# Which engine makes the low parts of the weights: a decoder layer in split float32 on eight cores

## The chip, the cores and the metric

The kernel runs on all 8 cores of one Trainium2 chip. Each core computes 64 of the 512 rows of the output and gets the whole stream of weights; no core talks to another. The metric is the device time of the slowest core in microseconds: the median of three runs, lower is better.

## The reference

One layer of a decoder in float32, width 1024, 512 tokens and 256 memory tokens. Three groups of heads (4 forgetting, 4 differential, 8 dilated; 64 wide) attend in parallel. Then come the output projection and a norm, cross-attention with 4 heads of 256 into the memory and a second norm, and a gated feed-forward of width 2816 with a causal convolution of width 3 and a third norm.

```python
DIL_CONFIGS = ((128, 1), (512, 4), (2048, 16))
def reference(x, mem, w_in, b_f, ..., w_o, ln1_g, ln1_b, w_mq, w_mkv, w_mo, ln2_g, ln2_b, w_up, conv_w, conv_b, w_down, ...):
        h = x @ w_in[l]
        fq, fk, fv, ff, dq, dk, dv, cq, ck, cv = jnp.split(h, split_points, axis=-1)
        fox_out = fox_attention(heads(fq, FOX_HEADS), heads(fk, FOX_HEADS), heads(fv, FOX_HEADS), ff, b_f[l])
        ...
        diff_out = diff_attention(dq.reshape(B, S, DIFF_HEADS, 2, DIFF_QK_DIM), ...)
        dil_out = dilated_mixture_attention(heads(cq, DIL_HEADS), heads(ck, DIL_HEADS), heads(cv, DIL_HEADS), dil_slopes)
        mix = jnp.concatenate([fox_out, diff_out, dil_out], axis=2).reshape(B, S, MIX_W) @ w_o[l]
        x = layer_norm(ALPHA * x + mix, ln1_g[l], ln1_b[l])
        x = layer_norm(ALPHA * x + memory_cross_attention(x, mem, w_mq[l], w_mkv[l], w_mo[l]), ln2_g[l], ln2_b[l])
        x = layer_norm(ALPHA * x + conv_glu_ffn(x, w_up[l], conv_w[l], conv_b[l], w_down[l]), ln3_g[l], ln3_b[l])
    return x
```

## The kernel before

**Split products.** A float32 product is made from three products in the faster format fp32r: high x high, low x high, high x low. For each strip of weights (128 x 1024, 512 KB) ScalarE rounds the high part (round_strip, L1099), and an engine subtracts it from the strip to get the low part (split_low, L1424 on VectorE, L598 on GpSimd). TensorE waits for the low part before it uses the strip (parts_wait). The strips are numbered in the order of their use: 24 early ones (k, v, q), then wo (FIRST_WO, 8), mq (8), mv (8), mo (8), then up and down of the feed-forward. mk and half of the up strips are used as they are. low_by_vector(n) says which engine makes the low part of strip n. From wo on there are eight places for parts (first six), taken in turn; a low part may be written when PART_FREE[n] strips have been used.

**Loads.** SP issues the loads in the order of the strips into 13 ring slots and 8 further ones. Each load waits until the low part of the strip that was in its slot has been made. The wait names the engine that makes it.

**The order.** Each engine has its own list of instructions, written out in the program, and semaphores between them. Around the change it is this:

- The attention runs in slots. In slot s the lists of TensorE hold the products of some strip, weigh_values of one head (L789), turn of the next (L770, it transposes the probabilities, which norm has scaled), and scores of a later one (L755). VectorE does score (L1546, bias and maximum out of PSUM), norm (L1554 and L1556), keep_output (L1572, L1578: high and low part of two heads' output), and low parts between them. ScalarE does the exponentials (L1176), keep_probs (L1183) and round_strip.
- HALVES is 16, so slots 16 to 19 are the last. In them TensorE has wo0 to wo5; wo6, weigh_values(15) and wo7 (L723) follow. VectorE's last keep_output comes behind the slots, then the first norm.
- layer_norm (L1624 to L1632): the sum with the residual and its statistics for each half, then the centring, two instructions. TensorE turns the rows in turn_norm (L844). gain_and_split applies the gain (L1640) and makes the low part in_lo (L1648) by pairs of tiles. The projection mq follows.
- Memory stage: TensorE carries the queries back through mk (L890), scores (L901), weighs the memory (weigh_memory, L934), applies mv (L950). VectorE makes the low part of every weighted tile (low_weighted, L1692), of which TensorE may be three ahead. Between divide(1), keep_turned(1) and the second half's low_weighted VectorE has the call split_lows(FIRST_MV + 5, FIRST_MO + 2).
- TensorE issues a few products of no use (warm_up, L688) ahead of each norm's turns.

GpSimd makes the low parts for which low_by_vector is false: six early ones and three at the start of the second group of values, then of wo the strips 5 and 7, of mq all but 2 and 7, of mv and mo the odd ones; 16 from wo on.

Of the kernel before, what the change touches and what calls it, by code (L numbers as in the profile page):

```python
# [103 lines left out]
N_SPLIT = len(SPLIT_UNITS)  # L104
# [4 lines left out]
def split_index(kind, n):  # L109
    return SPLIT_OF[UNIT_AT[kind, n]]  # L110
# [3 lines left out]
N_EARLY = split_index("wo", 0)  # L114
FIRST_WO, FIRST_MQ, FIRST_MV, FIRST_MO = [split_index(kind, 0) for kind in ("wo", "mq", "mv", "mo")]
FIRST_UP = sum(1 for u in SPLIT_UNITS if u < UNIT_AT["up", 0])
VALUES_END = [split_index("v", 3) + 1, split_index("v", 7) + 1]
PARTS = 4
# [28 lines left out]
def low_by_vector(n):  # L147

    if n < N_EARLY:
        return n < 2 or UNITS[SPLIT_UNITS[n]][0] == "q" or n >= GROUP_B + PARTS - 1  # L150
    if n < FIRST_MQ:
        return n < FIRST_WO + PARTS or n % 2 == 0
    if n < FIRST_MV:
        return n in (FIRST_MQ + 2, FIRST_MQ + 7)
    if n < FIRST_UP:
        return n % 2 == 0
    return True


# [50 lines left out]

AHEAD_ACT = {0: range(FIRST_WO + 4, FIRST_MQ), 1: range(FIRST_MQ, FIRST_MQ + 2)}


# [13 lines left out]
def is_fox(s):  # L229
    return ORDER[s] < FOX  # L230
# [4 lines left out]
HALVES = 2 * (N_EARLY - GROUP_B)  # L235
# [3 lines left out]
def score_step(slot):  # L239

    if slot < STEPS_A:
        return slot
    return slot - 2 if STEPS_A <= slot - 2 < HEADS else None
# [34 lines left out]
def build_layer(nc, stream, x_window, x_query, mem_rows, mem_cols, params, tables, last_norm, gate_sums, out):  # L278
# [8 lines left out]
    with ctx:  # L287
# [216 lines left out]
        def slot(u):  # L504
            s = SLOT[u]
            if s < RING:
                return ring[:, s, :]
            if s < RING + EXTRA:
                return extra[:, s - RING, :]
            rows, half = divmod(s - RING - EXTRA, 2)  # L510
            return (prob_rows, forget_rows)[rows][:, half * STRIP:(half + 1) * STRIP]

        def part(hi, n):

            p = PART_AT[n]
            for first, high, low in [(SCORED_PARTS, w_hi_last, w_lo_last), (PARTS, w_hi_more, w_lo_more),
                                     (0, w_hi, w_lo)]:
                if p >= first:
                    return (high if hi else low)[:, p - first, :]
# [64 lines left out]
        @block.gpsimd  # L584
        def _(pool):

            pool.memset(ident[:, :], 0.0).then_inc(zeroed, 1)
            pool.wait_ge(zeroed, 1)
            pool.affine_select(out=ident[:, :], in_=ident[:, :], compare_op=ALU.not_equal, fill=1.0, base=0,
                               pattern=[[-1, P]], channel_multiplier=1).then_inc(ident_made, 1)  # L590

            def split_low(n):

                u = SPLIT_UNITS[n]
                pool.wait_ge(part_hi, n + 1)
                if PART_FREE[n] > 0:
                    pool.wait_ge(split_used, PART_FREE[n])
                pool.tensor_tensor(part(False, n), slot(u), part(True, n).bitcast(F32),  # L598
                                   ALU.subtract).then_inc(part_lo_pool, 1)

            def make_bias(s):

                dst = bias[:, s % 4, :]
                if s == 0:
                    pool.wait_ge(tables_loaded, 16)
                if is_fox(s):
                    h = ORDER[s]
                    pool.wait_ge(forget_q_ready, 1)
                    pool.wait_ge(forget_k_ready, 16)
                    pool.tensor_scalar(dst, tab[:, 1, :], forget_q[:, h:h + 1], 1.0, ALU.add, ALU.mult)\  # L610
                        .then_inc(bias_scaled, 1)
                    pool.wait_ge(bias_scaled, s + 1)
                    pool.tensor_tensor(dst, dst, forget_k[:, h, :], ALU.subtract).then_inc(bias_made, 1)
                    return
                pool.tensor_scalar(dst, tab[:, 0, :], -DIFF_SLOPES[ORDER[s] - FOX], 1.0, ALU.mult, ALU.mult).then_inc(bias_scaled, 1)
                pool.wait_ge(bias_scaled, s + 1)
                pool.tensor_tensor(dst, dst, tab[:, 1, :], ALU.add).then_inc(bias_made, 1)

            for n in range(2, VALUES_END[0]):
                split_low(n)  # L620
                if n < 4:
                    make_bias(n - 2)
            make_bias(2)
            make_bias(3)
            for n in range(GROUP_B, GROUP_B + PARTS - 1):
                split_low(n)
            for n in range(N_EARLY, N_SPLIT):
                if not low_by_vector(n):
                    split_low(n)
        @block.tensor  # L630
        def _(pe):
            def forget_logits(t, k):
# [452 lines left out]
        def _(act):  # L1085
# [8 lines left out]
            def round_strip(n):  # L1094
                u = SPLIT_UNITS[n]
                act.wait_ge(slot_loaded[SLOT[u]], 16 * LOADS[u])
                if PART_FREE[n] > 0:
                    act.wait_ge(split_used, PART_FREE[n])
                act.activation(part(True, n), slot(u), ACT.Copy).then_inc(part_hi, 1)  # L1099
# [7 lines left out]
            def keep_values(g):  # L1107
                act.wait_ge(split_used, VALUES_END[g])
                for tok in (0, 2):
                    act.activation(v_tok[:, tok, 512 * g:512 * (g + 1)], ps[:, tok, :], ACT.Copy)\  # L1110
                        .then_inc(v_evac_act, 1)
# [86 lines left out]
            for slot_n in range(SLOTS):  # L1198
# [7 lines left out]
                if slot_n % 2 == 1 and slot_n < HALVES:  # L1206
# [3 lines left out]
                    elif slot_n == HALVES // 2 - 1:  # L1210
                        keep_values(1)
                for n in AHEAD_ACT.get(slot_n - HALVES, []):
                    round_strip(n)
# [189 lines left out]
        def _(vec):  # L1403
# [15 lines left out]
            def split_low(n):  # L1419
                u = SPLIT_UNITS[n]  # L1420
                vec.wait_ge(part_hi, n + 1)
                if PART_FREE[n] > 0:
                    vec.wait_ge(split_used, PART_FREE[n])
                vec.tensor_tensor(part(False, n), slot(u), part(True, n).bitcast(F32), ALU.subtract)\  # L1424
                    .then_inc(part_lo_vec, 1)
# [46 lines left out]
            def low_keys(j):  # L1472
                vec.wait_ge(k_hi_done, j + 1)
                kt = key_tile(j)
                vec.tensor_tensor(k_lo[:, kt, :], ps[:, j % 4, :], k_hi[:, kt, :].bitcast(F32), ALU.subtract)\  # L1475
                   .then_inc(k_evac, 1)
# [112 lines left out]
            for slot_n in range(SLOTS):  # L1589
                if slot_n in (10, 12, 14, 16):  # L1590
                    low_keys(slot_n // 2 - 1)
                if slot_n == HALVES:
                    split_low(FIRST_WO + 3)
                if slot_n >= 1 and score_step(slot_n - 1) is not None:
                    score(score_step(slot_n - 1))
                s = turn_step(slot_n)
                if s is not None:
                    norm(s)
                    if s >= 3 and s % 2 == 1:
                        keep_output((s - 3) // 2)  # L1600
                if slot_n >= 1 and score_step(slot_n - 1) is not None and 4 <= score_step(slot_n - 1) + 3 < HEADS:
                    make_bias(score_step(slot_n - 1) + 3)
                if slot_n % 2 == 0 and slot_n < HALVES and GROUP_B + PARTS - 1 + slot_n // 2 < N_EARLY:
                    split_low(GROUP_B + PARTS - 1 + slot_n // 2)
                if s is not None and s - 1 in RMS_STEPS:
                    scale_output(RMS_STEPS.index(s - 1))
                if slot_n == HALVES // 2 - 1:
                    keep_values(1)
                if slot_n in (10, 12, 14):
                    split_low(FIRST_WO + (slot_n - 10) // 2)  # L1610
                elif slot_n in (HALVES, HALVES + 1):
                    split_low(FIRST_WO + 4 + 2 * (slot_n - HALVES))
            keep_output(PAIRS - 1)
            split_low(FIRST_MQ + 2)

            def layer_norm(n, res, banks, half_done, last):

# [33 lines left out]
            def gain_and_split(n):  # L1651
                gain_pair(n, 0)
                gain_pair(n, 1)
                for c in range(KT // 2):
                    low_pair(n, c)
                    if c < 2:
                        gain_pair(n, c + 2)

            vec.wait_ge(xq_loaded, 16)
            layer_norm(0, xq_tok, WO_BANKS, (wo_half_done, 1), split_index("wo", 7))  # L1660
            split_low(FIRST_MQ + 7)
            gain_and_split(0)

            vec.wait_ge(x1_turned, 1)
            for h in range(2):
# [35 lines left out]

            def split_lows(first, end):
                for n in range(first, end):
                    if low_by_vector(n):
                        split_low(n)

            split_lows(FIRST_MV, FIRST_MV + 4)
            keep_scores(0)
# [234 lines left out]
```

## Time and profile before

| | us |
|---|---|
| median of 3 runs (lowest, highest) | 355.29 (355.07, 355.43) |
| the profiled execution, its own time | 354.62 |
| its span, slowest core (all cores) | 352.7 (350.8 to 352.7) |
| TensorE busy | 331.5 (94%) |
| VectorE busy | 218.2 (62%) |
| ScalarE busy | 186.2 (53%) |
| GpSimd busy | 75.8 (21%) |

The profile is of one execution, on the slowest core, core 3. Times in its rows are microseconds from the span's start. Matmuls are pipelined: the next starts before the one before it has ended, so starts tell the pace. A busy share is an average over all stages. The 1.9 us between the span and the execution's time lie before the first and behind the last instruction.

### The profile page before, as it was taken

What the parts mean: (1) busy time and instruction counts of PE and PEld (TensorE: products, weight loads), DVE (VectorE), ACT (ScalarE), POOL (GpSimd) and SP (SyncE); (2) the same over time, 40 slices, a digit from 0 to 9 for tenths busy, and PEclk for the clock granted to TensorE, in tenths of its full rate; (3) what the DMA queues carried; (4) which work ended last, traced back from release to release, by engine and by line L of the source; (5) the groups of instructions that cost most, each with busy time, mean ns of one, the idle gap of its engine ahead of it and who ended that gap; (6) DMA issues with size and microseconds to landing.
All of it is one profiled execution on the core that took longest, in us unless ns stands there. A gap on an engine that the chain in (4) does not pass through costs nothing.

```text
span 352.7 us, 4845 instructions; the slowest of 8 cores (350.8 to 352.7 us)
## 1 busy us (share of the span) xinstructions
PE 331.5 (94%) x1725; PEld 229.8 (65%) x1725; DVE 218.2 (62%) x426; ACT 186.2 (53%) x339; POOL 75.8 (21%) x39
## 2 busy tenths in 40 slices
PE   5999999999999999979699999799989999999991
PEld 4777877666677677547459999777534555555550
DVE  3741433667585475796702247674987787778876
ACT  4633413854444353737115558451886777777770
POOL 0049605340000000387501325190000000000000
PEclk9699999999999999998899999899999999999998
DMA  7999954692000313579984691999699999998001
GB/s 200 308 291 345 328 185 174 207 288 104 0 0 2 119 61 119 165 228 302 326 293 139 222 322 45 333 249 315 194 324 313 333 342 341 308 323 311 3 0 30
DMA packets 21094, 74.87 MB, mean 212 GB/s; under 512 B 2373, under 2 KB 2501, under 8 KB 20685
## 3 DMA queue, kind: packets, MB, share of 16 engines
q1 hardware_dynamic: 20618, 71.40, 62.9%
q10 hardware_dynamic: 453, 3.17, 2.9%
q8 instruction: 13, 0.21, 0.2%
q14 instruction: 10, 0.08, 0.1%
HBM read 74.29 MB, written 0.27 MB: 211 GB/s over the span
## 4 chain that ended last, share of the span: by engine, by line
PE 80%; DVE 10%; ACT 4%; issue 3%; DMA 2%; SPq 0%; DVEq 0%; ACTq 0%
PE ps L662 13%; PE ps L723 12%; PE ps L680 12%; PE ps L1006 9%; PE ps L1022 8%; PE ps L890 4%; PE ps L755 4%; PE ps L789 3%; PE ps L950 2%; DVE w_lo L1424 2%; PE ps L934 2%; PE ps L901 2%; PE ps L1054 2%; PE ps L1048 2%; PE ps L770 2%
## 5 line engine op out<-in xcount | busy, mean ns | idle before, releaser
L1099 ACT ACTIVATE w_hi<-ring 128x1024 fp32r<-128x1024 f32 x49 | 50.9, 1054 | 34.6 <-PE ps L662 13.3
L1424 DVE TENSOR_TENSOR w_lo<-ring,w_hi 128x1024 fp32r<-128x1024 f32 x33 | 48.1, 1475 | 8.6 <-ACT w_hi L1099 8.6
L598 POOL TENSOR_TENSOR w_lo<-ring,w_hi 128x1024 fp32r<-128x1024 f32 x16 | 43.0, 2704 | 32.9 <-ACT w_hi L1099 32.9
L662 PE MATMUL ps<-x_hi,w_hi 128*128 128x512 f32 x64 | 27.3, 426 | 2.9 <-DVE x_lo L1442 2.9
L598 POOL TENSOR_TENSOR w_lo_more<-ring,w_hi_more 128x1024 fp32r<-128x1024 f32 x4 | 10.1, 2517 | 85.2 <-ACT w_hi_more L1099 85.2
L1176 ACT ACTIVATE prob_rows<-prob_rows,neg_max 66x512 f32<-66x512 f32 x20 | 14.4, 722 | 23.2 <-DVE neg_max L1546 23.2
L1006 PE MATMUL ps<-ring,tab_rows 128*66 128x512 f32 x56 | 26.4, 593 | 0.0
L662 PE MATMUL ps<-x_lo,w_hi 128*128 128x512 f32 x64 | 26.2, 409 | 0.0
L662 PE MATMUL ps<-x_hi,w_lo 128*128 128x512 f32 x64 | 25.9, 405 | 0.0
L680 PE MATMUL ps<-w_hi,x_hi 128*128 128x512 f32 x64 | 25.9, 405 | 0.0
L680 PE MATMUL ps<-w_hi,x_lo 128*128 128x512 f32 x64 | 24.9, 390 | 0.0
L680 PE MATMUL ps<-w_lo,x_hi 128*128 128x512 f32 x64 | 24.9, 390 | 0.0
L1424 DVE TENSOR_TENSOR w_lo_more<-ring,w_hi_more 128x1024 fp32r<-128x1024 f32 x12 | 15.7, 1316 | 10.8 <-ACT w_hi_more L1099 10.8
L1475 DVE TENSOR_TENSOR k_lo<-ps,k_hi 128x512 fp32r<-128x512 f32 x8 | 5.5, 692 | 26.9 <-ACT k_hi L1105 26.9
L1546 DVE CUSTOM_DVE_ANT_0 prob_rows<-ps,bias_rows 66x512 f32<-66x512 f32 x20 | 13.4, 683 | 11.7 <-issue 10.4
L1344 ACT ACTIVATE bias_rows<-ps,cols 128x64 f32<-128x64 f32 x44 | 15.3, 402 | 9.6 <-PE ps L1033 9.5
L662 PEld LDWEIGHTS ps<-x_hi,w_hi 128*128 128x128 f32 x64 | 12.7, 198 | 9.6 <-issue 3.1
L1099 ACT ACTIVATE w_hi_more<-ring 128x1024 fp32r<-128x1024 f32 x16 | 16.5, 1048 | 0.0
L680 PEld LDWEIGHTS ps<-w_hi,x_hi 128*128 128x128 f32 x64 | 12.0, 188 | 5.3 <-issue 2.9
L662 PEld LDWEIGHTS ps<-x_hi,w_lo 128*128 128x128 f32 x64 | 12.7, 199 | 2.9
L662 PEld LDWEIGHTS ps<-x_lo,w_hi 128*128 128x128 f32 x64 | 12.7, 199 | 2.5
L680 PEld LDWEIGHTS ps<-w_hi,x_lo 128*128 128x128 f32 x64 | 12.0, 188 | 2.6
(249 smaller groups left out, 774.4 us busy)
## 6 DMA issues: line engine op xcount, KB each, us to landing
ring<-stream SPq DMA_DIRECT2D x97, 512.0 KB, 10.3
extra<-stream SPq DMA_DIRECT2D x18, 512.0 KB, 10.6
forget_rows<-stream SPq DMA_DIRECT2D x7, 512.0 KB, 11.5
prob_rows<-stream SPq DMA_DIRECT2D x6, 512.0 KB, 10.8
x_raw<-x_window SPq DMA_DIRECT2D x8, 256.0 KB, 6.7
ring<-stream SPq DMA_DIRECT2D x4, 256.0 KB, 7.0
mem_t<-mem_cols ACTq DMA_DIRECT2D x1, 1024.0 KB, 10.7
mem_tok<-mem_rows ACTq DMA_DIRECT2D x1, 1024.0 KB, 14.9
```

Of the source, the lines that this page charges most:

```text
L598: pool.tensor_tensor(part(False, n), slot(u), part(True, n).bitcast(F32), ALU.subtract).then_inc(part_lo_pool, 1)
L662: mm = pe.matmul(ps[:, bank, :], w[:, rows], x[:, k, :], start=(k == 0 and t == 0), stop=(k == KT - 1 and t == 2))
L680: mm = pe.matmul(ps[:, tok, :], x[:, 2 * q + k, ts], w[:, cs], start=(q == 0 and k == 0 and t == 0), stop=(q == 3 and k == 1 and t == 2))
L723: mm = pe.matmul(ps[0:NQ, banks[h], :], x[:, n, :], w[:, cs], start=(n == 0 and t == 0), stop=(n == KT - 1 and t == 2))
L755: mm = pe.matmul(ps[0:NQ, S_BANK[m], :], q[rows, kt, :], k[rows, kt, :], start=(t == 0), stop=(t == 2))
L890: mm = pe.matmul(ps[:, MEMQ_BANKS[j % 2], h * NQ:h * NQ + WIDE], slot(u)[:, c:c + P], act_flat[:, f * NQ:f * NQ + WIDE], start=(k == 0), s ...
L1006: mm = pe.matmul(ps[0:NQ, UP_BANKS[i % 2], :], x1[:, k, :], slot(u)[:, cs], start=(k == 0), stop=(k == KT - 1))
L1022: mm = pe.matmul(ps[0:NQ, UP_BANKS[i % 2], :], x[:, k, :], w[:, cs], start=(k == 0 and t == 0), stop=(k == KT - 1 and t == 2))
L1099: act.activation(part(True, n), slot(u), ACT.Copy).then_inc(part_hi, 1)
L1176: act.activation(row, row, ACT.Exp, bias=neg_max[:, m:m + 1], scale=-1.0, accum_out=den[:, m:m + 1]).then_inc(exp_done, 1)
L1344: ins = act.activation(conv[:, i % 2, j, :], ps[:, UP_T_BANKS[g][i % 2], j % 2 * NQ + HALO:(j % 2 + 1) * NQ], ACT.Identity, bias=col(COL_C ...
L1424: vec.tensor_tensor(part(False, n), slot(u), part(True, n).bitcast(F32), ALU.subtract)\
```

## The change

low_by_vector loses its rules for the strips from wo on, so it is true for all of them. GpSimd's list ends behind the three low parts of the early values. VectorE gets the 16 low parts at these places: in slots 16 to 19 by the new table AHEAD_VEC (wo4, wo5; wo6, wo7; mq0; mq1, mq2), mq3 and mq4 behind the last keep_output, mq5 ahead of the first norm's gains, mq6 and mq7 behind gain_and_split, and those of mv and mo inside the calls of split_lows that were there. No other engine's list changes; the waits for low parts, of TensorE and of SP, now name VectorE.

```diff
@@ -148,12 +148,6 @@
 
     if n < N_EARLY:
         return n < 2 or UNITS[SPLIT_UNITS[n]][0] == "q" or n >= GROUP_B + PARTS - 1
-    if n < FIRST_MQ:
-        return n < FIRST_WO + PARTS or n % 2 == 0
-    if n < FIRST_MV:
-        return n in (FIRST_MQ + 2, FIRST_MQ + 7)
-    if n < FIRST_UP:
-        return n % 2 == 0
     return True
 
 
@@ -210,6 +204,8 @@
 
 
 
+AHEAD_VEC = {0: (FIRST_WO + 4, FIRST_WO + 5), 1: (FIRST_WO + 6, FIRST_WO + 7), 2: (FIRST_MQ,),
+             3: (FIRST_MQ + 1, FIRST_MQ + 2)}
 AHEAD_ACT = {0: range(FIRST_WO + 4, FIRST_MQ), 1: range(FIRST_MQ, FIRST_MQ + 2)}
 
 
@@ -624,9 +620,6 @@
             make_bias(3)
             for n in range(GROUP_B, GROUP_B + PARTS - 1):
                 split_low(n)
-            for n in range(N_EARLY, N_SPLIT):
-                if not low_by_vector(n):
-                    split_low(n)
         @block.tensor
         def _(pe):
             def forget_logits(t, k):
@@ -1608,10 +1601,11 @@
                     keep_values(1)
                 if slot_n in (10, 12, 14):
                     split_low(FIRST_WO + (slot_n - 10) // 2)
-                elif slot_n in (HALVES, HALVES + 1):
-                    split_low(FIRST_WO + 4 + 2 * (slot_n - HALVES))
+                for n in AHEAD_VEC.get(slot_n - HALVES, []):
+                    split_low(n)
             keep_output(PAIRS - 1)
-            split_low(FIRST_MQ + 2)
+            for n in (FIRST_MQ + 3, FIRST_MQ + 4):
+                split_low(n)
 
             def layer_norm(n, res, banks, half_done, last):
 
@@ -1658,8 +1652,10 @@
 
             vec.wait_ge(xq_loaded, 16)
             layer_norm(0, xq_tok, WO_BANKS, (wo_half_done, 1), split_index("wo", 7))
-            split_low(FIRST_MQ + 7)
+            split_low(FIRST_MQ + 5)
             gain_and_split(0)
+            for n in (FIRST_MQ + 6, FIRST_MQ + 7):
+                split_low(n)
 
             vec.wait_ge(x1_turned, 1)
             for h in range(2):
@@ -1701,8 +1697,7 @@
 
             def split_lows(first, end):
                 for n in range(first, end):
-                    if low_by_vector(n):
-                        split_low(n)
+                    split_low(n)
 
             split_lows(FIRST_MV, FIRST_MV + 4)
             keep_scores(0)
```

Two places of VectorE's list. The first is the end of the attention, from wo6's low part to the first norm's first instruction. Line numbers after the change are smaller by 6 or 7 (L1417 is L1424, L1549 is L1556, L1565 and L1571 are keep_output's). Before:

```order
L1424 TENSOR_TENSOR w_lo<-ring,w_hi 128x1024
L1546 ISA prob_rows,neg_max<-ps,bias_rows 66x512
L1546 ISA neg_max 66x1
L1554 RECIPROCAL rden<-den 66x1
L1556 TENSOR_SCALAR prob_rows<-prob_rows,rden 66x512
L1554 RECIPROCAL rden<-den 66x1
L1556 TENSOR_SCALAR prob_rows<-prob_rows,rden 66x512
L1572 CAST in_hi<-ps 128x66
L1578 TENSOR_TENSOR in_lo<-ps,in_hi 128x66
L1572 CAST in_hi<-ps 128x66
L1578 TENSOR_TENSOR in_lo<-ps,in_hi 128x66
L1424 TENSOR_TENSOR w_lo_more<-ring,w_hi_more 128x1024
```

After, the same stretch but for score(15) (it stands where it stood), from norm(14) on, with wo6 and wo7 ahead of it:

```order
L1547 RECIPROCAL rden<-den 66x1
L1549 TENSOR_SCALAR prob_rows<-prob_rows,rden 66x512
L1417 TENSOR_TENSOR w_lo<-ring,w_hi 128x1024
L1547 RECIPROCAL rden<-den 66x1
L1549 TENSOR_SCALAR prob_rows<-prob_rows,rden 66x512
L1565 CAST in_hi<-ps 128x66
L1571 TENSOR_TENSOR in_lo<-ps,in_hi 128x66
L1417 TENSOR_TENSOR w_lo<-ring,w_hi 128x1024
L1417 TENSOR_TENSOR w_lo_more<-ring,w_hi_more 128x1024
L1565 CAST in_hi<-ps 128x66
L1571 TENSOR_TENSOR in_lo<-ps,in_hi 128x66
L1417 TENSOR_TENSOR w_lo_more<-ring,w_hi_more 128x1024
```

mq0 now stands between the two norms, mq1 and mq2 between the last two keep_outputs, and mq3 (the last row, with mq4 behind it) where mq2 stood.

The second place is the memory stage, from the copy of the second half's probabilities to the low parts of its weighted tiles. Before:

```order
L1686 COPY forget_rows<-ps 128x2x132
L1424 TENSOR_TENSOR w_lo<-ring,w_hi 128x1024 x2
L1692 TENSOR_TENSOR gated<-ps,gated 128x132 x8
L1699 TENSOR_TENSOR in_lo<-ps,in_hi 128x264
L1424 TENSOR_TENSOR w_lo_more<-extra,w_hi_more 128x1024
```

After:

```order
L1682 COPY forget_rows<-ps 128x2x132
L1417 TENSOR_TENSOR w_lo_last<-ring,w_hi_last 128x1024
L1417 TENSOR_TENSOR w_lo<-ring,w_hi 128x1024 x4
L1688 TENSOR_TENSOR gated<-ps,gated 128x132 x8
L1695 TENSOR_TENSOR in_lo<-ps,in_hi 128x264
L1417 TENSOR_TENSOR w_lo_more<-extra,w_hi_more 128x1024
```

Five low parts (mv5, mv6, mv7, mo0, mo1) stand where two stood (mv6, mo0).

## Rows read from the trace of the kernel before

**Rows 1.** TensorE's waits: for whom, us in total, times, longest

```profile
PE ps L934 <- DVE gated L1692: 2.1, 1, 2.1
...
PE ps L770 <- DVE prob_rows L1556: 1.7, 2, 0.9
PE ps L844 <- DVE bias_rows L1632: 1.7, 1, 1.7
```

**Rows 2.** VectorE's timeline, 149 to 171: start, us, instruction, count, idle before

```profile
149.58 3.02 DVE L1424 TENSOR_TENSOR w_lo<-ring,w_hi 128x1024 fp32r<-128x1024 f32 x1
152.53 0.68 DVE L1546 CUSTOM_DVE_ANT_0 prob_rows<-ps,bias_rows 66x512 f32<-66x512 f32 x1
...
153.32 1.80 DVE L1556 TENSOR_SCALAR prob_rows<-prob_rows,rden 66x512 f32<-66x512 f32 x1
...
155.23 2.38 DVE L1556 TENSOR_SCALAR prob_rows<-prob_rows,rden 66x512 f32<-66x512 f32 x1
...
161.72 2.32 DVE L1424 TENSOR_TENSOR w_lo_more<-ring,w_hi_more 128x1024 fp32r<-128x1024 f32 x1
163.97 0.67 DVE L1624 SCALAR_TENSOR_TENSOR bias_rows<-xq_tok,ps 66x512 f32<-66x512 f32 x1
...
166.95 2.30 DVE L1632 TENSOR_SCALAR bias_rows<-bias_rows,den 66x512 f32<-66x512 f32 x2
169.17 1.21 DVE L1424 TENSOR_TENSOR w_lo<-ring,w_hi 128x1024 fp32r<-128x1024 f32 x1
```

**Rows 3.** GpSimd's timeline, 148 to 173

```profile
148.94 8.38 POOL L598 TENSOR_TENSOR w_lo<-ring,w_hi 128x1024 fp32r<-128x1024 f32 x3
...
168.53 4.07 POOL L598 TENSOR_TENSOR w_lo<-ring,w_hi 128x1024 fp32r<-128x1024 f32 x1
```

**Rows 4.** VectorE's timeline around the second norm, GpSimd at rest

```profile
245.67 0.88 DVE L1632 TENSOR_SCALAR bias_rows<-bias_rows,den 66x512 f32<-66x512 f32 x2
...
248.62 0.28 DVE L1648 TENSOR_TENSOR in_lo<-tab_rows,in_hi 128x132 fp32r<-128x132 f32 x1
...
251.86 2.35 DVE L1424 TENSOR_TENSOR w_lo_more<-ring,w_hi_more 128x1024 fp32r<-128x1024 f32 x2
```

**Rows 5.** TensorE's timeline, 151 to 173

```profile
151.92 0.39 PE L755 MATMUL ps<-k_hi,q_lo 64*66 64x512 f32 x1
...
153.78 0.68 PE L789 MATMUL ps<-prob_t,v_tok 128*64 128x66 f32 x8
...
156.18 0.68 PE L789 MATMUL ps<-prob_t,v_tok 128*64 128x66 f32 x8 [0.48 <-ACT prob_t L1183]
...
158.06 0.44 PE L723 MATMUL ps<-w_hi,in_hi 128*66 128x512 f32 x1
...
172.81 0.69 PE L723 MATMUL ps<-w_hi,in_lo 128*66 128x512 f32 x1 [0.82 <-DVE in_lo L1648]
```

**Rows 6.** ScalarE's timeline: mq2 and mq3; mv7, mo0 and mo1

```profile
158.51 1.99 ACT L1099 ACTIVATE w_hi_more<-ring 128x1024 fp32r<-128x1024 f32 x2
...
214.29 2.95 ACT L1099 ACTIVATE w_hi<-ring 128x1024 fp32r<-128x1024 f32 x3
```

**Rows 7.** VectorE's timeline, memory stage: mv6 and mo0

```profile
216.52 5.67 DVE L1424 TENSOR_TENSOR w_lo<-ring,w_hi 128x1024 fp32r<-128x1024 f32 x2
```

**Rows 8.** Stretches: busy us (count) of PE, PEld, DVE, ACT, POOL; clock, DMA share, GB/s

```profile
158.90:162.30 3.40, 3.08 (x14) 1.74 (x13) 0.95 (x3) 3.40 (x5) 1.72 (x1) 0.50 1.00 304
...
172.50:175.90 3.40, 3.09 (x8) 1.74 (x9) 1.99 (x8) 0.62 (x2) 0.10 (x1) 0.50 1.00 340
...
252.00:327.00 75.00, 73.28 (x283) 36.79 (x282) 59.27 (x118) 56.88 (x100) 0.00 (x0) 1.00 0.97 315
```

**Rows 9.** The load of down15 (line L549's view), then its rounding in ScalarE's timeline

```profile
L549 SPq DMA_DIRECT2D forget_rows<-stream x1: 582/582/582, 299.6 to 299.6; - x1
...
DMA to landing us min/median/max: 18.0/18.0/18.0
...
321.51 1.05 ACT L1099 ACTIVATE w_hi_last<-forget_rows 128x1024 fp32r<-128x1024 f32 x1
```

## The prediction, made before the result was known

> **What bounds the kernel now.** I read the waits of TensorE first, then the timelines of the engines around each wait, then the granted clock and the loads. TensorE is busy for 94% of the span, so only what makes it wait, or runs it at half clock, is worth anything. Its later waits are for VectorE, not for GpSimd: in all 1.7 us for the normalised probabilities of the last two heads, 1.7 us for the first norm's centred rows, and 2.1 us in the memory stage [rows 1]. No low part of GpSimd is in that list. So moving the low parts cannot pay by being finished sooner; it pays only through what GpSimd does to VectorE.
>
> **What GpSimd does to VectorE.** From 148.94 to 157.32 GpSimd makes three low parts on end [rows 3]. In that time VectorE's low part of wo6 takes 3.02 us, and the two scalings of the last heads take 1.80 and 2.38 us [rows 2]. Where GpSimd rests, two scalings of the same shape take 0.88 us together and two low parts 2.35 us, so starts lie about 1.14 us apart [rows 4]. The same holds in the first norm: mq2's low part 2.32 us, the two centrings 2.30 instead of 0.88 [rows 2, 4]. The second scaling ends at 157.61, 0.3 us behind the end of GpSimd's third part: VectorE stands until GpSimd's instruction is over. It isn't one-sided: at 169.17 a low part on VectorE takes 1.21 us and GpSimd's own beside it 4.07 [rows 2, 3].
>
> The Trainium skill (SBUF — State Buffer, "Who interferes with whom") says that VectorE and GpSimd share a port pair, held for a whole instruction by whichever came first, and that a VectorE instruction with one SBUF input outside the two-port modes doesn't contend. By that rule the order of issue decides, and an edit that takes GpSimd off gives VectorE nothing where VectorE came first; the trace agrees at 169.17 (1.21 us). By it the sum below is unchanged, as it takes only the instructions that the rows show stretched.
>
> **Cost of a low part on VectorE.** 16 low parts go from GpSimd (2.8 us each at 148.94 [rows 3]) to VectorE. I price each at 1.14 us: the pair at 251.86 ran with ScalarE rounding beside it and loads at full rate [rows 4]. The dear bound is the 2.3 to 3.0 us of rows 2; it is the price if something other than GpSimd stretches them. I take the cheap end, because the dear ones all stand beside GpSimd.
>
> **Last heads (slots 16 to 19), in the old trace's time.** wo5 goes behind wo4 where VectorE was idle before it had to score head 14; that score moves by 0.1 us and nothing waits for it. wo6 and wo7 then run from 149.58 to 151.86. The scores of head 15 are in PSUM at 151.92 + 0.39 = 152.31 [rows 5], so score(15) starts at 152.4 instead of 152.53: wo7 is hidden. norm(14)'s scaling starts 0.79 us later (153.32 less 152.53), 153.2, and takes 0.45: 153.65 instead of 155.12. mq0's low part is new here: 154.8. norm(15) follows, its scaling over at 155.45 instead of 157.61. TensorE isn't free as early: its weighing at 153.78 takes 0.61 until the next starts, so turn(14) starts at 154.4 [rows 5]. weigh(14) follows 0.9 us behind (156.18 less 155.12 and a signal of 0.15): 155.3, and turn(15) at 155.9. wo6 waits for pair 6's high and low (about 0.5 us behind weigh(14)): 156.55 instead of 158.06, a new wait of 0.35 us. Its six products take 1.5 us at full clock, weigh(15) 0.68 as the weighing at 153.78: done at 158.75.
>
> Meanwhile VectorE makes mq1 (156.5 to 157.6) and mq2. mq2's high part comes from ScalarE only behind the copy of turn(15): it began at 158.51 [rows 6], which moves with turn(15) to 156.7; ready 157.7, low part 157.75 to 158.9. Queued behind it is the last keep_output, wanted at 158.8: covered but for 0.1 us. Behind that mq3 and mq4 stand ahead of the norm, where before only mq2 did: mq2 began at 161.72, which becomes 159.3; two parts of 1.14 end at 161.55. mq4's high part is ready at 159.7, so VectorE doesn't starve. The norm starts at 161.55 instead of 163.97 [rows 2]: **2.4 us**. Projection wo7 is long done by then (about 160.6), so here VectorE, with one low part more, is what is late next.
>
> **First norm.** Sums and statistics read PSUM or are not stretched: 166.95 less 163.97 = 2.98 us, kept. From the centring to the first finished in_lo the second norm, with one low part between as here, needs 248.62 + 0.28 less 245.67 = 3.23 us [rows 4]. So in_lo stands at 161.55 + 2.98 + 3.23 = 167.8 instead of 172.81 [rows 5]: **5.0 us** in all up to here. mq6 and mq7 come behind gain_and_split, which ends about 5.1 us after the centring (169.7): 170.8 and 172.0. TensorE reaches them after 16 and 19 products of 0.22 us: 171.5 and 172.2. They fit, mq7 with 0.2 us.
>
> **Clock.** In 172.5 to 175.9 the granted clock was 0.50 (1.2 of 2.4 GHz) and eight products took 3.4 us; it had fallen after TensorE's waits around the norm [rows 8]. Those waits shrink to below 0.7 us (the centring comes as the warm-up ends), as in the second norm, after which the clock stayed at 1.00 [rows 8]. At full clock the seven or eight products take half: **1.5 us**.
>
> **Memory stage.** Ahead of low_weighted of the second half now stand five low parts (mv5, mv6, mv7, mo0, mo1) instead of two. The two took 5.67 us [rows 7], five take 5 x 1.14 = 5.7. Their high parts are ready in time: ScalarE rounds three of them from 214.29 for 2.95 us [rows 6]. So the 2.1 us wait [rows 1] stays as it is: **0**. The six before the second norm (mo2 to mo7) end with ScalarE's roundings, as before: 0.
>
> **Loads.** SP's queue waits for low parts in order. mv5's low part comes 9 us later relative to TensorE, which holds up4's load; but up5, next behind it, waited for mv6 anyway. In the last stage the DMA share is 0.97 at 315 GB/s [rows 8], so it matters whether loads move along. They do: their releases hang on VectorE's low parts behind the second norm, which move with everything else. The tightest late one, down15, is issued at 299.6, lands 18.0 us later and is rounded at 321.51 [rows 9]: 3.9 us of room. **0**.
>
> **Sum.** 5.0 + 1.5 = 6.5 us from the profiled execution's 354.62 (span 352.7 and 1.9 around it): 348.1. The median shown is 355.29, 0.67 above that execution; less 6.5 it is **348.8**.
>
> **Rivals.**
> *The clock falls all the same.* Waits of 0.35 to 0.7 us remain, and in 158.9 to 162.3 it was 0.50 too [rows 8]. If it stays low behind the norm, 1.5 us are lost: 350.3. If it also falls at wo6 and weigh(15), about half of their 2.2 us is added before keep_output, 1.1 us: 351.4. The slowest of eight cores counts, which speaks for this. Against: the waits that preceded it are 0.9 and 1.7 us long. Chance 0.28.
> *More than that.* The 2.1 us wait of the memory stage [rows 1] may shrink, because low_weighted is reached sooner, and with it a stretch at half clock behind it: up to 1.6 us more, 347.2. Chance 0.12.
> *Given back.* ScalarE or the loads don't follow and the last stage runs at their pace. If loads kept their times, down15 would land 2.6 us too late for a TensorE 6.5 us ahead; with a second such place the gain is 0 to 3 us: 352 to 355.3. Against: the releases move. Chance 0.06.
> *Slower.* VectorE's low parts are slow by themselves beside loads and ScalarE, and GpSimd is innocent. Then each costs c instead of 1.14 us: two are ahead of score(15), one ahead of norm(15), two ahead of the norm, one in it, five in the memory stage, some 11 on the path, and the gain is gone at c = 1.14 + 6.5 / 11 = 1.7 us. At 2.3 us it would be 355.3 + 11 x 0.6 = 362. Against it: 1.14 at 251.86 with both beside it [rows 4]. Chance 0.04.
> That the change doesn't do what it says can be left out: GpSimd's row of low parts is simply gone.
>
> **Chances.** Forecast 348.8 with 0.50 (own range 348.0 to 349.7), rivals as above. Range 347.0 to 351.6: it holds the forecast, the clock rival and most of the larger gain, and leaves out the last two. About 0.2% (0.7 us) is what a measurement of this kernel tells from no change: faster 0.94, within it 0.02, slower 0.04.
>
> **What would show it.** Right: no L1424-type subtraction above 1.3 us and no scaling above 0.5 from 146 us on; turn(15) near 155.9; the norm's first instruction near 161.6; first in_lo near 167.8; clock 1.00 behind the norm; TensorE's 2.1 us wait in the memory stage still there. Wrong: low parts still over 2 us, TensorE waiting for w_lo in the query projection or for keep_output, ScalarE waiting for loads after the second norm.

## The result: 349.99 us, 1.5% faster, in the range but 1.2 us above the forecast

The changed kernel takes 349.99 us (median of 4 runs, 349.54 to 350.80) against 355.36 beside it; the ratio is 0.985, interval 0.983 to 0.987. Forecast were 348.8 us and 347.0 to 351.6. The direction and most steps held; the step on the clock did not, and it makes the difference. Medians are over all runs of a kernel, while ratios leave out the runs in which the cores of one die ran at a lower clock and took longer, so kernels are best compared by ratio.

The page of the changed kernel: its span, the engines and the chain by engine. The profiled execution took 349.54 us; its slowest core is core 5.

```profile
span 347.5 us, 4845 instructions; the slowest of 8 cores (345.6 to 347.5 us)
PE 329.3 (95%) x1725; PEld 228.6 (66%) x1725; DVE 220.5 (63%) x442; ACT 186.2 (54%) x339; POOL 30.0 (9%) x23
PE 81%; DVE 8%; ACT 4%; issue 3%; DMA 2%; SPq 0%; DVEq 0%; ACTq 0%
```

GpSimd lost 45.8 us of work and VectorE, which does that work now, is busy only 2.3 us longer (218.2 before): 16 low parts more, 19.5 us at 1.22, and some 17 us less of instructions stretched by GpSimd. The kernel gains less than that, because only what VectorE is late with on the path counts.

TensorE's waits after (for whom; us in total, times, longest), which answer to [rows 1] (L927 is L934, L1688 is L1692):

```profile
PE ps L927 <- DVE gated L1688: 2.2, 1, 2.2
...
PE ps L837 <- ACT rstd_diag L1225: 0.9, 1, 0.9
PE ps L716 <- DVE in_hi L1565: 0.8, 1, 0.8
```

The 1.7 us for the scaled probabilities are gone, the 1.7 at the norm's turns are 0.9, and the 2.1 us of the memory stage are still there. New is 0.8 us for the last keep_output.

VectorE's timeline after, the last heads and the first norm (start, us, instruction, count, idle before), against [rows 2]:

```profile
148.67 2.35 DVE L1417 TENSOR_TENSOR w_lo<-ring,w_hi 128x1024 fp32r<-128x1024 f32 x2
151.75 0.69 DVE L1539 CUSTOM_DVE_ANT_0 prob_rows<-ps,bias_rows 66x512 f32<-66x512 f32 x1 [0.73 <-issue]
...
152.56 0.49 DVE L1549 TENSOR_SCALAR prob_rows<-prob_rows,rden 66x512 f32<-66x512 f32 x1
...
154.28 0.48 DVE L1549 TENSOR_SCALAR prob_rows<-prob_rows,rden 66x512 f32<-66x512 f32 x1
...
157.12 1.23 DVE L1417 TENSOR_TENSOR w_lo_more<-ring,w_hi_more 128x1024 fp32r<-128x1024 f32 x1 [0.83 <-ACT w_hi_more L1092]
158.26 0.22 DVE L1565 CAST in_hi<-ps 128x66 fp32r<-128x66 f32 x1
...
160.93 0.68 DVE L1618 SCALAR_TENSOR_TENSOR bias_rows<-xq_tok,ps 66x512 f32<-66x512 f32 x1
...
163.92 0.88 DVE L1626 TENSOR_SCALAR bias_rows<-bias_rows,den 66x512 f32<-66x512 f32 x2
```

Two low parts take 2.35 us where one took 3.02; the scalings take 0.49 and 0.48 instead of 1.80 and 2.38; the centrings 0.88 instead of 2.30. From 146 us on no subtraction of 1024 columns is above 1.23 us.

The two traces are of different cores, which start up to 2 us apart because of their first loads. So I measure from the start of VectorE's last k_lo, just ahead of the first thing that changed, and take the median over the eight cores of each profile. I call this the table's measure. The points are read from each core's timeline:

| us after the last k_lo | before | foretold | after |
|---|---|---|---|
| last keep_output begins | 20.5 | 17.7 | 17.7 |
| first norm begins | 22.9 | 20.3 | 20.4 |
| first in_lo ready | 31.7 | 26.6 | 26.6 |
| query projection done | 43.9 | 37.4 | 39.3 |
| second norm begins | 101.0 | 94.5 | 96.8 |
| end | 211.1 | 204.6 | 206.8 |

(Foretold: the prediction's 158.9, 161.55 and 167.8 less 141.23, where k_lo stands on core 3; from there on the median before less 6.5.) Up to the first in_lo the working held to 0.1 us and 5.1 us are gained. Then 1.8 us are missing in the query projection. The 0.5 us that seem to be lost behind it are not lost on any core: the kernel before is a mix of cores at half and at full clock, and a median of such a mix can't be taken apart by subtraction. Core by core, from the end of the query projection to the second norm, it takes 57.4 us before and 57.5 after where the clock falls on the way, and 55.8 before and 55.9 after where it does not.

### The profile page after: what moved, and what is told of

It reads as the page before. It is cut to its first block, busy times and chain, and to the rows that moved or that the text cites. A ratio compares the mean times of both kernels' runs of the same rounds, so it can differ in the third digit from the quotient of the medians.

```text
span 347.5 us, 4845 instructions; the slowest of 8 cores (345.6 to 347.5 us)
## 1 busy us (share of the span) xinstructions
PE 329.3 (95%) x1725; PEld 228.6 (66%) x1725; DVE 220.5 (63%) x442; ACT 186.2 (54%) x339; POOL 30.0 (9%) x23
## 4 chain that ended last, share of the span: by engine, by line
PE 81%; DVE 8%; ACT 4%; issue 3%; DMA 2%; SPq 0%; DVEq 0%; ACTq 0%
PE ps L655 13%; PE ps L716 12%; PE ps L673 12%; PE ps L999 9%; PE ps L1015 8%; PE ps L883 4%; PE ps L748 4%; PE ps L782 3%; PE ps L943 2%; PE ps L927 2%; PE ps L894 2%; PE ps L1047 2%; PE ps L1041 2%; DMA x_raw<-x_window 2%; PE ps L763 2%
## 5 line engine op out<-in xcount | busy, mean ns | idle before, releaser
L1417 DVE TENSOR_TENSOR w_lo<-ring,w_hi 128x1024 fp32r<-128x1024 f32 x40 | 49.1, 1249 | 8.8 <-ACT w_hi L1092 8.8
L1417 DVE TENSOR_TENSOR w_lo_more<-ring,w_hi_more 128x1024 fp32r<-128x1024 f32 x16 | 19.4, 1223 | 10.4 <-ACT w_hi_more L1092 10.4
L594 POOL TENSOR_TENSOR w_lo<-ring,w_hi 128x1024 fp32r<-128x1024 f32 x9 | 21.4, 2397 | 23.6 <-ACT w_hi L1092 23.6
L1417 DVE TENSOR_TENSOR w_lo_last<-ring,w_hi_last 128x1024 fp32r<-128x1024 f32 x12 | 14.5, 1219 | 1.6 <-ACT w_hi_last L1092 1.6
```

## Where the rest went: the clock

The stretch of the query projection on three of the cores (busy us and count of TensorE, its weight loads, VectorE, ScalarE, GpSimd; then granted clock, DMA share, GB/s), cores 0, 1 and 5 in this order:

```profile
166.00:171.00 5.00, 4.98 (x29) 3.69 (x30) 4.82 (x14) 1.25 (x4) 0.00 (x0) 1.00 1.02 314
...
166.00:171.00 5.00, 5.00 (x18) 2.93 (x18) 4.76 (x13) 1.25 (x4) 0.00 (x0) 0.66 1.01 319
...
166.00:171.00 5.00, 4.99 (x19) 3.04 (x19) 4.82 (x14) 1.25 (x4) 0.00 (x0) 0.66 0.96 332
```

The granted clock is 1.00 on core 0, which kept 2.4 GHz, and 0.66 on cores 1 and 5, which were at 1.2 GHz for 3.4 of the 5 us. Five of the eight cores fell so. The counts of products can't be compared, as each window holds another share of the 16 small turns. The first and the thirteenth product of the query projection can, on core 0 and then on core 5:

```profile
168.02 0.42 PE L716 MATMUL ps<-w_hi,in_hi 128*66 128x512 f32 x1
170.82 0.40 PE L716 MATMUL ps<-w_hi_last,in_hi 128*66 128x512 f32 x1
...
166.89 0.62 PE L716 MATMUL ps<-w_hi,in_hi 128*66 128x512 f32 x1
171.26 0.39 PE L716 MATMUL ps<-w_hi_last,in_hi 128*66 128x512 f32 x1
```

They are 2.80 us apart on core 0 and 4.37 on core 5. By the table's measure the three cores that kept the clock are done with the query projection at 37.7 or 37.8, those that fell at 39.2 or 39.3: the fall costs 1.5 us. TensorE's timeline on core 5 shows what came before:

```profile
157.04 0.68 PE L782 MATMUL ps<-prob_t,v_tok 128*64 128x66 f32 x8
158.54 0.45 PE L716 MATMUL ps<-w_hi,in_hi 128*66 128x512 f32 x1 [0.81 <-DVE in_hi L1565]
...
159.98 3.96 PE L681 MATMUL ps<-ident 128*128 128x128 f32 x34
164.88 2.00 PE L837 MATMUL ps<-rstd_diag,bias_rows 66*128 66x66 f32 x16 [0.94 <-ACT rstd_diag L1225]
166.89 0.62 PE L716 MATMUL ps<-w_hi,in_hi 128*66 128x512 f32 x1
167.30 0.63 PE L716 MATMUL ps<-w_lo,in_hi 128*66 128x512 f32 x1
```

Two pauses, 0.81 and 0.94 us, and products 0.43 us apart from 166.89 on (0.23 at full clock). The prediction had 0.35 and next to none there. The second pause ends with ScalarE's diagonal:

```profile
164.48 0.35 ACT L1225 ACTIVATE rstd_diag<-ident,den 66x66 f32<-66x66 f32 x1
```

The cores that kept the clock have the same two pauses (0.8 and 0.94 on core 0), so they make the fall possible and not certain.

## Experiments

**The changed kernel again.** Unchanged, for a time in the same series.

> The changed kernel once more, to have its time beside the others of this series. 350.0 us, ratio to the kernel before 0.985. The waits of TensorE as in its profile: 2.2 us in the memory stage, 0.8 for keep_output, 0.9 at the norm's turns; the clock at half behind the first norm on some of the cores and not on others.

349.65 us (349.43 to 352.26, 4 runs), ratio 0.984 (0.978 to 0.990). Four of eight cores had the half clock behind the norm.

**Is it GpSimd that stretches VectorE's instructions?** VectorE keeps all low parts; GpSimd works on a tile of its own, and nobody waits for it (low_before is the rule of the kernel before).

```diff
+        junk = sb("junk", [P, 992])
...
+            pool.memset(junk[:, :], 0.0).then_inc(junk_made, 1)
+            made = 1
+            for n in range(N_EARLY, N_SPLIT):
+                if not low_before(n):
+                    pool.wait_ge(part_hi, n + 1)
+                    pool.wait_ge(junk_made, made)
+                    pool.tensor_tensor(junk[:, :], junk[:, :], junk[:, :], ALU.subtract).then_inc(junk_made, 1)
+                    made += 1
```

> The changed kernel, VectorE making all low parts, and GpSimd does 16 subtractions of nearly the same size (128x992) on a tile of its own, each released when the old low part was; nobody waits for them. Theory (GpSimd stretches VectorE's instructions that read SBUF on both sides): VectorE's low parts go to 2 to 3 us again, and as there are more of them on the path than before, the time is above that of the kernel before: 356 to 364 us. Rival (the gain comes from where the low parts stand, GpSimd is innocent): 350.0 us, low parts at 1.22 us.

363.51 us, ratio 1.021 (1.017 to 1.025): work that nobody uses costs some 13.5 us against the changed kernel. VectorE's timeline, then GpSimd's (the third row is the second instruction of the row above it):

```profile
146.16 4.00 DVE L1437 TENSOR_TENSOR w_lo_more<-ring,w_hi_more 128x1024 fp32r<-128x1024 f32 x2 [1.24 <-ACT w_hi_more L1112]
...
152.46 4.00 DVE L1437 TENSOR_TENSOR w_lo<-ring,w_hi 128x1024 fp32r<-128x1024 f32 x2
...
153.59 2.86 DVE L1437 TENSOR_TENSOR w_lo<-ring,w_hi 128x1024 fp32r<-128x1024 f32 x1
...
158.36 1.21 DVE L1437 TENSOR_TENSOR w_lo<-ring,w_hi 128x1024 fp32r<-128x1024 f32 x1
...
172.08 1.45 DVE L1646 TENSOR_SCALAR bias_rows<-bias_rows,den 66x512 f32<-66x512 f32 x2
...
147.15 4.71 POOL L641 TENSOR_TENSOR junk<-junk 128x992 f32<-128x992 f32 x2 [70.97 <-ACT w_hi_more L1112]
152.64 5.51 POOL L641 TENSOR_TENSOR junk<-junk 128x992 f32<-128x992 f32 x2 [0.78 <-ACT w_hi L1112]
163.37 9.48 POOL L641 TENSOR_TENSOR junk<-junk 128x992 f32<-128x992 f32 x4 [5.22 <-ACT w_hi_more L1112]
...
210.66 1.84 POOL L641 TENSOR_TENSOR junk<-junk 128x992 f32<-128x992 f32 x1 [5.62 <-ACT w_hi_last L1112]
```

Of two low parts that meet GpSimd, 4.00 us together, the first is begun ahead of GpSimd's subtraction and isn't stretched; the second, begun at 153.59 while GpSimd's is under way, takes 2.86. The one at 158.36, between GpSimd's works, takes 1.21 in the same run. It goes both ways: GpSimd's subtraction takes 1.84 us alone (at 210.66), and its pair from 152.64 on 5.51. By the table's measure the norm begins 7.0 us later than in the changed kernel, the first in_lo comes 7.5 later, and 5.1 more are lost up to the second norm. It is dearer than the kernel before, as expected where VectorE has more low parts on the path. The prediction's rival, low parts that are slow by themselves, falls, and so does the one that the gain comes from where the low parts stand.

**Does GpSimd have to read?** The same with two fills instead of a subtraction.

```diff
-                    pool.tensor_tensor(junk[:, :], junk[:, :], junk[:, :], ALU.subtract).then_inc(junk_made, 1)
-                    made += 1
+                    for _ in range(2):
+                        pool.wait_ge(junk_made, made)
+                        pool.memset(junk[:, :], 0.0).then_inc(junk_made, 1)
+                        made += 1
```

> As the series with subtractions of its own on GpSimd, but each of the 16 is two fills of the same tile with zero: GpSimd writes SBUF and reads nothing. The Trainium skill (SBUF — State Buffer, Who interferes with whom) says that a VectorE instruction with two SBUF inputs contends with a GpSimd instruction that reads SBUF and not with one that only writes, and that one in a two-port mode contends with both. By it: low parts 1.22 us, the scalings that meet a fill stretched by up to the fill's length, about 351 us. If any work of GpSimd stretches VectorE's: low parts over 1.5 us, 355 us or more.

Two runs, 353.76 us and one of 366.29 that a ratio would leave out, so this rests on the profile of the first. Its slowest core had its first loads late (its last k_lo 4.2 us behind the changed kernel's median); by the table's measure the first in_lo comes at 27.4 and the end at 207.2, 0.7 and 0.4 us behind the changed kernel. VectorE's timeline and GpSimd's:

```profile
151.94 1.15 DVE L1571 TENSOR_SCALAR prob_rows<-prob_rows,rden 66x512 f32<-66x512 f32 x1
...
153.39 2.35 DVE L1439 TENSOR_TENSOR w_lo<-ring,w_hi 128x1024 fp32r<-128x1024 f32 x2
...
167.97 1.62 DVE L1648 TENSOR_SCALAR bias_rows<-bias_rows,den 66x512 f32<-66x512 f32 x2
...
149.83 8.40 POOL L643 MEMSET junk<- 128x992 f32 x8 [70.90 <-ACT w_hi_more L1114]
```

In the midst of 8.4 us of fills two low parts take 2.35 us, undisturbed, while a scaling takes 1.15 instead of 0.48 and the centrings 1.62 instead of 0.88. So a subtraction with two inputs in SBUF meets GpSimd's reads only, and a scaling from SBUF to SBUF meets its writes too. The Trainium skill (SBUF — State Buffer, "Who interferes with whom") says that a VectorE instruction with two SBUF inputs contends with a GpSimd instruction that reads SBUF and not with one that only writes, and that one in a two-port mode, which tensor_scalar can enter, contends with GpSimd. The trace agrees with the first half, and the stretched scalings fit the second.

**Which stage gains?** One run has the change for wo and mq alone, the other for mv and mo alone.

```diff
# wo and mq alone (on the changed kernel)
+    if FIRST_MV <= n < FIRST_UP:
+        return n % 2 == 0
# mv and mo alone (on the kernel before)
-    if n < FIRST_UP:
-        return n % 2 == 0
```

> The change for wo and mq alone; GpSimd keeps the odd low parts of mv and mo. By the sum of the prediction the memory stage gave 0 (five low parts of 1.14 us for two of 2.8), so this has the whole gain: 350.0 us and TensorE's wait of 2.1 to 2.2 us in the memory stage. If GpSimd's absence there was worth something, it is slower than the change by that, up to 2 us.

Ratio 0.983 (0.979 to 0.986), four runs from 349.48 to 350.65 and one of 370.86 that the ratio leaves out: the whole gain.

> The change for mv and mo alone; wo and mq as before. Theory (all of the gain is in the last heads and the first norm): as the kernel before, 355.3 us (within 0.7). If the memory stage gains: faster by up to 2 us.

355.80 us, ratio 1.000 (0.997 to 1.003): nothing. Five low parts of 1.14 us take just the place of two disturbed ones. In the changed kernel, where they are the same:

```profile
211.21 1.22 DVE L1417 TENSOR_TENSOR w_lo_last<-ring,w_hi_last 128x1024 fp32r<-128x1024 f32 x1
212.34 4.62 DVE L1417 TENSOR_TENSOR w_lo<-ring,w_hi 128x1024 fp32r<-128x1024 f32 x4
216.88 0.69 DVE L1688 TENSOR_TENSOR gated<-ps,gated 128x132 fp32r<-128x132 f32 x3
```

From the first one's start to low_weighted's it takes 5.67 us; the two of [rows 7] took 5.60 so measured.

**What lets the clock fall behind the norm?** Nine more products of no use ahead of the turns.

```diff
-WARM_START, WARM_NORMS = 9, (17, 12)
+WARM_START, WARM_NORMS = 9, (26, 12)
```

> The changed kernel with 26 products of no use instead of 17 ahead of the first norm's turns, about 2 us more, so that TensorE has no 0.9 us pause before them. If this pause lets the clock fall behind the norm: clock 1.00 there on all cores, 348.5 us. If the later pause (for the first gains) or the slow small products of the turns do it: the clock falls as before and the turns start later, 350 to 351 us.

Ratio 0.982 (0.976 to 0.988), runs of 348.94, 349.06, 351.53 and one of 396.39 that the ratio leaves out: by time alone not to be told from the changed kernel. The clock can be told: no core fell. The query projection's stretch on core 5, in the same columns as above, and its first and thirteenth product:

```profile
166.00:171.00 5.00, 5.00 (x31) 3.56 (x31) 4.48 (x14) 1.26 (x4) 0.00 (x0) 1.00 0.98 313
...
167.45 0.43 PE L716 MATMUL ps<-w_hi,in_hi 128*66 128x512 f32 x1
170.27 0.40 PE L716 MATMUL ps<-w_hi_last,in_hi 128*66 128x512 f32 x1
```

They are 2.82 us apart, against 4.37 in the changed kernel. The first in_lo comes at 27.2 instead of 26.6 by the table's measure, as the extra products hold up the turns, which takes back a part: the query projection is done at 38.4 on every core.

**Fewer low parts ahead of low_weighted.**

```diff
             keep_turned(0)
+            split_low(FIRST_MV + 5)
             keep_scores(1)
...
-            split_lows(FIRST_MV + 5, FIRST_MO + 2)
+            split_lows(FIRST_MV + 6, FIRST_MO + 1)
             for f in range(KT):
                 low_weighted(1, f)
             low_values(0)
-            split_lows(FIRST_MO + 2, FIRST_UP)
+            split_lows(FIRST_MO + 1, FIRST_UP)
```

> The changed kernel with mv5's low part moved into an idle time of VectorE ahead of the second scores' copy and mo1's behind low_weighted, so that three low parts stand there instead of five. If VectorE's five low parts are what TensorE waits for in the memory stage (2.2 us), 2.27 us less of them take the wait away: 347.8 us, and 346.5 where the clock no longer falls behind it. If the wait is for something else (memo banks, ScalarE's roundings): 349.7 us.

346.52 us (345.49 to 347.53, 4 runs), ratio 0.973 (0.967 to 0.980). TensorE's wait for low_weighted is gone, and no core has the half clock that seven of eight had behind it in the profile of the change. From query projection to second norm it takes 53.7 us on every core instead of 57.5. The one core of the changed kernel that kept its clock there took 55.9: of the 3.8 us 2.2 are the wait and 1.6 the clock.

**Low parts out of the first norm's way.**

```diff
-            for n in (FIRST_MQ + 3, FIRST_MQ + 4):
-                split_low(n)
...
-            split_low(FIRST_MQ + 5)
+            split_low(FIRST_MQ + 3)
             gain_and_split(0)
-            for n in (FIRST_MQ + 6, FIRST_MQ + 7):
+            for n in range(FIRST_MQ + 4, FIRST_MQ + 8):
                 split_low(n)
...
-            for h in range(2):
-                for n in range(KT):
+            for h, first in ((0, 0), (1, 0), (0, 4), (1, 4)):
+                for n in range(first, first + 4):
...
-                    if h == 1 and n == 3:
+                    if h == 1 and n == 6:
```

> The changed kernel with mq3 and mq4 no longer ahead of the first norm: mq3 goes where mq5 was, mq4 to mq7 behind gain_and_split, and TensorE's query projection goes in the order strips 0 to 3 both halves, then 4 to 7, so that it doesn't wait for them. If VectorE's low parts set the norm's start (two of 1.14 us, less 0.9 for the products of wo7 that end in the meantime): the norm starts 1.2 to 1.3 us sooner, 348.4 us. If TensorE then waits for mq4 or later ones: 349 to 350 us.

Ratio 0.977 (0.970 to 0.984), four runs from 346.88 to 348.70, and 362.02 and 364.83 that the ratio leaves out. The norm begins 19.0 us after k_lo instead of 20.4. TensorE, core 5:

```profile
160.41 3.96 PE L681 MATMUL ps<-ident 128*128 128x128 f32 x34
164.20 1.90 PE L837 MATMUL ps<-rstd_diag,bias_rows 66*128 66x66 f32 x16
165.94 0.42 PE L716 MATMUL ps<-w_hi,in_hi 128*66 128x512 f32 x1
```

The turns follow the products of no use without a pause, and on all eight cores the clock behind them was 1.00. The query projection is done at 36.3 instead of 39.3.

**Both placements.** The two diffs above together.

> The two placements together: three low parts instead of five ahead of the memory stage's low_weighted, and mq3 to mq7 behind the first norm with the query projection in two groups. They lie in different stages, and what each gives moves all behind it, so the gains add: 349.7 less 3.2 and less 1.5 to 2.7 is 344 to 345 us, ratio to the kernel before 0.970. If VectorE or the loads of the last stage become the bound, less: 346.5 us, and ScalarE's roundings wait for loads behind the second norm.

344.26 us (343.47 to 345.02, 6 runs), ratio 0.969 (0.966 to 0.971). The gains add, and this beats both kernels: 3.1% below the kernel before. No core shows half clock from its last k_lo to the final 6 us. From the second norm to the end it takes 110.1 us, as in the kernel before and in the changed one, so the loads hold up nothing there.

**mq2's low part behind the last keep_output.** On top of both.

```diff
-             3: (FIRST_MQ + 1, FIRST_MQ + 2)}
+             3: (FIRST_MQ + 1,)}
...
             keep_output(PAIRS - 1)
+            split_low(FIRST_MQ + 2)
```

> As the run with both placements, and mq2's low part behind the last keep_output instead of ahead of it. TensorE waited 0.81 us for keep_output, of which about 0.5 us is VectorE waiting for mq2's high part and making its low part; 0.3 is the latency that is always there. If so: the wait falls to 0.3 us and the first norm, which now starts when wo7's first half is done, starts 0.5 us sooner: 0.5 us below the run with both. If mq2's low part only moves the wait (the norm then starts behind it): no gain, within 0.2 us.

Ratio 0.971 (0.968 to 0.974), five runs from 343.85 to 346.48 and one of 374.43 that the ratio leaves out: no gain to be seen. TensorE's wait for keep_output fell to 0.3 us as expected, but by the table's measure the norm begins only 0.26 us sooner (18.76 against 19.02), because mq2's low part now stands ahead of it until then. A quarter of a microsecond is less than the cores' first loads vary.

## Why the prediction was right, and where it was not

- **GpSimd stretches VectorE's instructions, and that is all the change takes away: right**, and shown by putting unused work back on GpSimd (363.5 us). One reading beside it was loose: the prediction took its row at 169.17 for a case in which VectorE came first, but GpSimd's row had begun at 168.53 [rows 3]. VectorE was then in its centrings, which the low part follows without a break, and GpSimd's took 4.07 us. So the starts of two rows don't tell which of the two goes first.
- **1.14 us for a low part on VectorE: right**, from start to start, at every place from 146 us on, with ScalarE and the loads beside it.
- **Last heads, 2.4 us: right in the sum** (22.9 to 20.4), with two errors in its steps that cancel on TensorE's side. The prediction let wo6 wait for the pair that weigh(14) belongs to; keep_output(6) is of heads 12 and 13 and had been ready, so wo6 followed at once. Therefore weigh(15) was done earlier, and keep_output, queued behind mq2's low part as foretold, was late by 0.5 us, not 0.1: TensorE's new 0.81 us wait. Neither reached the norm, which hung on VectorE's two low parts as foretold.
- **First norm, 5.0 us up to in_lo: right** (5.1).
- **Clock, 1.5 us: the price right, the step wrong.** The fall costs 1.5 us on the cores that have it, but most still have it. "Those waits shrink to below 0.7 us" is the sentence that failed. The turns need ScalarE's diagonal (rstd_diag), which is there 0.9 us after the products of no use end; the prediction looked at the centring alone. With that pause 14 of 32 cores fell to half clock (the change, its repeat, the wo-and-mq run and the run with three low parts); without it 0 of 32 did (longer warm-up, norm's low parts moved, both, and both with mq2 late), though the first pause of 0.8 us is still there in all but the last of them. In the run with fills, which has a third pause of 0.74 us behind the turns, 8 of 8 fell. The rival "the clock falls all the same" came true on five of eight cores, and the slowest counts. Its 350.3 us is close to the measured 350.0. Its dearer form, a fall at wo6 as well, came true on no core. The prediction took 0.28 for the rival and put more on the likeliest case than the trace bore out: the second norm, its witness for a clock that stays, has no pause at all ahead of its turns in the kernel before:

```profile
243.79 2.84 PE L688 MATMUL ps<-ident 128*128 128x128 f32 x24
246.64 2.00 PE L844 MATMUL ps<-rstd_diag,bias_rows 66*128 66x66 f32 x16
```

- **Memory stage, 0: right** (355.8 us for that half alone, and within 0.1 us core by core). The one difference is the clock: behind the wait of 2.1 to 2.2 us seven cores fell after the change, five before. As which cores fall differs from run to run, that isn't shown to be the change's doing.
- **Loads, 0: right.** In the last stage the share of the DMA engines stayed 0.97 (the row below, against [rows 8]), and ScalarE waits for no load there. From the second norm to the end it takes 110.1 us before, after, and with both placements, where 11 us are gained in all.

```profile
246.00:321.00 75.00, 73.30 (x283) 36.69 (x281) 59.28 (x118) 57.53 (x101) 0.00 (x0) 1.00 0.97 315
```

- **Rival "more than that", the memory stage's wait going by itself: no.** Its price of up to 1.6 us was too low as well: once the wait was made to go, wait and clock together gave 3.8 us.

## What to carry to other kernels

Before work goes to GpSimd "because it is idle", look at what VectorE does in that time: if its instructions read two tensors in SBUF, or scale from SBUF to SBUF, each may stand until GpSimd's instruction is over, and one engine may do both works in nearly the time that it took for its own. When an instruction is moved to a busier engine, price the waits behind it by what is queued, count how many stand ahead of the next thing that TensorE needs, and move those first. And when a forecast leaves pauses of TensorE of almost a microsecond close together, take the clock as open, not as won. Where the clock falls on some cores and not on others, compare core by core from an instruction that all have, and compare cores of the same clock.

## What the runs showed of the hardware

- VectorE's two-input subtraction of 128x1024 takes 1.22 us alone. Begun while a subtraction of GpSimd (2.35 us alone) was under way, it took 2.3 to 3.4 us in the kernel before, but for the one at 169.17, which kept 1.2 while GpSimd's took 4.07 [rows 2, 3]. Beside fills it keeps 1.2 us, while a scaling of 66x512 goes from 0.48 to as much as 1.15.
- Two pauses of TensorE of 0.81 and 0.94 us stood before the clock's fall from 2.4 to 1.2 GHz, which came on 14 of 32 cores in four profiles that have them; with the second pause filled or gone, on none of 32. Behind a single pause of 2.2 us in the memory stage seven of eight cores fell, without it none. Which cores fall differs from run to run.
